# Four small stages of each layer are folded into their neighbours, and the front of the delta rule runs in one stage

### What is the reference?

```python
# each layer
h = modulated_rmsnorm(x)                       # 1280 x 1024
p = h @ w_in                                   # columns of the four groups
hyena(p[:, :768])                              # long convolution
q, k = axial_rope(q), axial_rope(k)            # windowed attention, latent tokens only
window_attention(q, k, v, sink)
s = q @ k.T * scale + rpb[row diff, col diff]  # neighbourhood attention, masked columns NEG
# gated delta rule
qkv = silu(depthwise_conv4(p[..., :768]))
q, k = l2norm(q) * HEAD_DIM ** -0.5, l2norm(k)
g = -exp(a_log) * softplus(a + dt_bias); beta = sigmoid(b)
o = forward(q, k, v, g, beta) + backward(q, k, v, g, beta)   # chunks of 64 tokens
y4 = rmsnorm(o, norm_g) * silu(gate)
x = x + gate_mod * (concat(y1, y2, y3, y4) @ w_out)
x = x + gate_mod2 * moe(modulated_rmsnorm(x))
```

### What does the change do?

Rotation and bias move into the projection stages: a hook after each group of products on TensorE, and one after every second group on VectorE. The bias stage's own loads go behind the first weights.

```diff
-def project(nc, g, st, tag, load, loads, groups):
+def project(nc, g, st, tag, load, loads, groups, pe_side, dve_side):
...
+            def copied(m):
+                pe.wait_ge(took[m % 2], m // 2 + 1)
...
                 mm.then_inc(group_ready, 1)
+                pe_side(pe, n, copied)
...
+                dve_side(dve, n)
...
+            def rotate(pe, n, copied):
+                if n == 0:
+                    pe.wait_ge(rope_loaded, 32)
+                for m, (f, c) in enumerate(spans):
+                    if groups_of[m] + 2 == n:
+                        copied(groups_of[m])
+                        wait(pe, tmp_ready, m - 1)
+                        nc.tensor.matmul(g.ps[:, 4 + m % 2, :], rot[:], qk[:, f, c * BANK:(c + 1) * BANK], start=True, stop=True).then_inc(rotated, 1)
+            def combine(dve, n):
+                if n == 0:
+                    dve.wait_ge(rope_loaded, 32)
+                    nc.vector.memset(zero[:], 0.0)
+                    dve.wait_ge(small_loaded, 32)
+                    nc.vector.tensor_scalar(sinks[:], sinks[:], -1.0, None, ALU.mult)
+                for m, (f, c) in enumerate(spans):
+                    if n - 2 <= groups_of[m] + 2 < n:
+                        cols = slice(c * BANK, (c + 1) * BANK)
+                        dve.wait_ge(rotated, m + 1)
+                        wait(dve, roped, m - 1)
+                        nc.vector.tensor_tensor(tmp[:, m % 2], g.ps[:, 4 + m % 2, :], rope[:, 1, cols], ALU.mult).then_inc(tmp_ready, 1)
+                        nc.vector.tensor_tensor(qk[:, f, cols], qk[:, f, cols], rope[:, 0, cols], ALU.mult).then_inc(scaled, 1)
+                        dve.wait_ge(tmp_ready, m + 1)
+                        dve.wait_ge(scaled, m + 1)
+                        nc.vector.tensor_tensor(qk[:, f, cols], qk[:, f, cols], tmp[:, m % 2], ALU.add).then_inc(roped, 1)
...
+                sp.dma_start(rope[:], g.t_rope.rearrange("i p n -> p i n")).then_inc(rope_loaded, 16)
+                sp.dma_start(rot[:], g.t_rot).then_inc(rope_loaded, 16)
                 sp.dma_start(w[:, :, 256:], wv[:, :, 256:]).then_inc(rest_loaded, 16)
...
-        with ExitStack() as early:
...
-            with nc.Block() as block:
...
-                @block.tensor
-                def _(pe):
-                    pe.wait_ge(rope_loaded, 32)
-                    for n, (f, c) in enumerate(spans):
-                        wait(pe, tmp_ready, n - 1)
-                        nc.tensor.matmul(g.ps[:, n % 2, :], rot[:], qk[:, f, c * BANK:(c + 1) * BANK], start=True, stop=True).then_inc(rotated, 1)
...
-                        nc.vector.tensor_tensor(qk[:, f, cols], qk[:, f, cols], tmp[:, n % 2], ALU.add).then_inc(roped, 1)
+                    feature_groups(g, [qk[:, f] for f in range(3)], lambda f, k: w[:, k, f * P:(f + 1) * P]) + token_groups(g, v, P, lambda k: w[:, k, 384:512]),
+                    rotate, combine)
...
-            with nc.Block() as block:
-                @block.sync
-                def _(sp):
-                    sp.dma_start(rpb[:], g.na_rpb[l].rearrange("h r c -> (h r) c")).then_inc(sel_loaded, 16)
-                    sp.dma_start(sel[:], g.t_na_sel).then_inc(sel_loaded, 16)
...
-                @block.tensor
-                def _(pe):
-                    pe.wait_ge(sel_loaded, 32)
...
-                    for n in range(8):
...
+            names = "rpb_loaded sel_loaded rpb_turned rpb_filled rpb_ready bias_ready bias_taken".split()
...
+                sp.dma_start(w[:, :, 0:2 * P], wv[:, :, 0:2 * P]).then_inc(first_loaded, 16)
+                sp.dma_start(rpb[:], g.na_rpb[l].rearrange("h r c -> (h r) c")).then_inc(rpb_loaded, 16)
+                sp.dma_start(sel[:], g.t_na_sel).then_inc(sel_loaded, 16)
+                sp.dma_start(w[:, :, 2 * P:], wv[:, :, 2 * P:]).then_inc(rest_loaded, 16)
+            def spread(pe, n, copied):
+                if n == 0:
+                    pe.wait_ge(rpb_loaded, 16)
+                    nc.tensor.transpose(g.ps[0:31, 6, 0:4 * NR], rpb[:], g.ident[0:4 * NR, 0:4 * NR]).then_inc(rpb_turned, 1)
+                if 1 <= n <= 8:
+                    m = n - 1
+                    if m == 0:
+                        pe.wait_ge(rpb_ready, 1)
+                        pe.wait_ge(sel_loaded, 16)
+                    wait(pe, bias_taken, m - 1)
+                    for i in range(8):
+                        ck = 8 * m + i
+                        mm = nc.tensor.matmul(g.ps[:, 4 + m % 2, i * 4 * NR:(i + 1) * 4 * NR], sel[:, ck * P:(ck + 1) * P], rpbT[:],
+                                              start=True, stop=True)
+                    mm.then_inc(bias_ready, 1)
...
+                    nc.vector.tensor_scalar(rpbT[0:31, :], g.ps[0:31, 6, 0:4 * NR], 1.0 / SCALE, None, ALU.mult).then_inc(rpb_ready, 1)
+                for m in range(max(n - 3, 0), min(n - 1, 8)):
+                    dve.wait_ge(bias_ready, m + 1)
+                    for rr in range(2):
+                        half = slice(rr * HD, (rr + 1) * HD)
...
+                            last = nc.vector.tensor_copy(bias[half, h, rr:rr + NR, 8 * m:8 * m + 8], src)
+                    last.then_inc(bias_taken, 1)
+                if n == 10:
                     dve.wait_ge(bias_taken, 8)
...
                         nc.vector.tensor_copy(inner[half, :, rr:rr + NA_KR, :], bias[half, :, 3 + rr:3 + rr + NA_KR, :])
...
-        with ExitStack() as early:
...
+                    + token_groups(g, v, 2 * P, lambda k: w[:, k, 512:768]), spread, place)
```

```diff
-def stage_gdn(nc, g, l):
...
+class MixInput:
...
+        self.w = st.sb("w_out", [P, KD, D])
+        self.gate = st.sb("gate", [P, NT, GW])
+        self.o_sum = st.sb("o_sum", [P, NT, GW])
...
+    def load(self, sp):
+        g, l = self.g, self.l
+        wv = g.w_out[l].rearrange("(k p) n -> p k n", p=P)
+        sp.dma_start(self.w[:, 0:2], wv[:, 0:2]).then_inc(self.w_loaded, 16)
+        sp.dma_start(self.w[:, 4:], wv[:, 4:]).then_inc(self.w_loaded, 16)
+        for s in range(2):
+            rows_of = g.w_out[l, 256 + s * P:256 + (s + 1) * P, :].rearrange("(r p) n -> p r n", p=HD)
+            sp.dma_start(self.w[s * HD:(s + 1) * HD, 2:4], rows_of).then_inc(self.w_loaded, 16)
...
+        s = g.yT[:, KD - 2:KD, :]
...
+            place_of = mi.w[:].rearrange("p k n -> p (k n)")
...
+            ab = part(NT, 16)
+            cum = part(3, P)
...
+                            sp.dma_start(wg[:], wv[:, :, GD0 + 3 * GW:]).then_inc(wg_loaded, 16)
+                            for i, src in enumerate((g.gdn_a_log, g.gdn_dt_bias)):
+                                sp.dma_start(al[:, i], src[l].rearrange("(o d) h -> o (d h)", o=1).to_broadcast([P, 8])).then_inc(al_loaded, 16)
+                            sp.dma_start(ng[:, 0], g.gdn_norm[l].rearrange("(o n) -> o n", o=1).to_broadcast([P, C])).then_inc(ng_loaded, 16)
+                            sp.dma_start(cum[:], g.tables["t_gd_cum"]).then_inc(masks_loaded, 16)
+                            for n in M:
+                                sp.dma_start(M[n][:], g.tables[f"t_{n}"]).then_inc(masks_loaded, 16)
...
+                    pool.memset(o_sum[:], 0.0)
+                    pool.wait_ge(ng_loaded, 16)
+                    pool.wait_ge(gate_taken, NT)
+                    x = gate[:].rearrange("p t (h n) -> p (t h) n", n=C)
+                    nc.gpsimd.tensor_tensor(x, x, ng[:].to_broadcast([P, 4 * NT, C]), ALU.mult)
...
-                    for f in range(6):
-                        project_tile(f)
-                        if f >= 1:
-                            turn_tile(f - 1)
-                    turn_tile(5)
-                    pe.wait_ge(wg_loaded, 16)
-                    for t in range(NT):
-                        for k in range(KD):
-                            mm = nc.tensor.matmul(g.ps[:, 7, t * 16:(t + 1) * 16], g.hT[:, k, t * P:(t + 1) * P],
-                                                  wg[:, k, GW:GW + 16], start=k == 0, stop=k == KD - 1)
-                    mm.then_inc(ab_ready, 1)
-                    for t in range(NT):
...
+                    def gates(t):
                         wait(pe, gate_taken, t - 1)
                         for k in range(KD):
-                            mm = nc.tensor.matmul(g.ps[:, 5 + t % 2, 0:GW], g.hT[:, k, t * P:(t + 1) * P],
-                                                  wg[:, k, 0:GW], start=k == 0, stop=k == KD - 1)
+                            mm = nc.tensor.matmul(g.ps[:, 5 + t % 2, 0:GC], g.hT[:, k, t * P:(t + 1) * P],
+                                                  wg[:, k, :], start=k == 0, stop=k == KD - 1)
                         mm.then_inc(gate_ready, 1)
...
+                    project_tile(0)
+                    for f in range(1, 4):
+                        project_tile(f)
+                        turn_tile(f - 1)
+                    pe.wait_ge(wg_loaded, 16)
+                    for t in range(3):
+                        gates(t)
+                    turn_tile(3)
```

(217 more changed lines are left out.)

217 lines of the change are left out of this document (48 added, 169 removed).

### Where does the old version spend its time?

One profiled execution on the slowest core, in us unless ns is written; L12 is line 12 of the kernel. 1 busy time (PEld: TensorE's weight loads), 2 busy tenths in 40 slices (PEclk: granted clock), 3 DMA queues, 4 the chain that ended last, 5 costly groups with the idle time before them and its releaser, 6 DMA issues. The chain is left out here.

```text
span 4782.6 us, 76357 instructions
## 1 busy us (share of the span) xinstructions
PE 3989.3 (83%) x30032; PEld 2463.0 (51%) x30033; DVE 1795.4 (38%) x3846; ACT 747.6 (16%) x1576; POOL 516.1 (11%) x592
## 2 busy tenths in 40 slices
PE   6998899958859899999736988898688778999991
PEld 2446675657754444444303456565677734444440
DVE  3334334256653411111154316053366634111116
ACT  2002122111111111111102003041111111111111
POOL 0000000011103311001130000000011123101003
PEclk7999899889989999999856997999799989999996
DMA  8000100030013336776294010000000033567746
GB/s 323 29 21 10 36 1 23 14 150 2 3 40 134 135 141 240 287 271 254 102 416 166 0 30 10 27 15 23 9 3 2 2 134 146 200 248 276 288 177 237
DMA packets 172127, 553.21 MB, mean 116 GB/s; under 512 B 43888, under 2 KB 75016, under 8 KB 140074
## 3 DMA queue, kind: packets, MB, share of 16 engines
q1 hardware_dynamic: 123498, 381.77, 22.0%
q0 software_dynamic: 27936, 93.38, 5.5%
q10 hardware_dynamic: 20448, 74.46, 3.8%
HBM read 448.68 MB, written 100.87 MB: 115 GB/s over the span
## 5 line engine op out<-in xcount | busy, mean ns | idle before, releaser
L2446 PE MATMUL ps<-wgu_ex,hT 128*128 x1696 | 754.6, 598 | 11.7 <-issue 8.9
L2446 PEld LDWEIGHTS ps<-wgu_ex,hT 128*128 128x128 f32 x1696 | 318.2, 193 | 373.1 <-issue 373.1
L2426 PE MATMUL ps<-wd_ex,hidT_moe 128*128 x848 | 381.7, 593 | 2.1 <-DVE hidT_moe L2520 2.1
L2514 DVE TENSOR_TENSOR hid_moe<-sg_moe,ps 128x256 f32<-128x256 f32 x106 | 44.6, 421 | 701.1 <-ACT sg_moe L2484 701.1
L1996 PE MATMUL ps<-w_mix,mixed 128*128 128x512 f32 x576 | 253.9, 600 | 38.7 <-DMA w_mix<-in_w_out 38.7
L2426 PEld LDWEIGHTS ps<-wd_ex,hidT_moe 128*128 128x128 f32 x848 | 153.2, 191 | 155.5 <-issue 155.5
L1235 PE MATMUL ps<-hT,w_gd 128*128 128x512 f32 (+1 forms) x576 | 212.3, 530 | 10.5 <-DMA w_gd<-in_w_in 10.5
L1996 PEld LDWEIGHTS ps<-w_mix,mixed 128*128 128x128 f32 x576 | 109.7, 193 | 172.0 <-issue 132.5
L521 PE MATMUL ps<-hT,w_hy 128*128 128x512 f32 (+1 forms) x480 | 197.1, 573 | 0.7 <-DMA w_hy<-in_w_in 0.7
L1586 PE MATMUL ps<-T_gd,LT_gd 64*64 64x64 f32 x3200 | 147.1, 238 | 55.1 <-DVE TT_gd L1816 30.6
L2506 DVE COPY y_moe<-ps 128x512 f32<-128x512 f32 x106 | 73.3, 691 | 302.5 <-PE ps L2426 302.5
(11 more groups left out here) (424 smaller groups left out, 6296.8 us busy)
## 6 DMA issues: line engine op xcount, KB each, us to landing
wgu_ex<-in_moe_gate SPq DMA_DIRECT2D x64, 1024.0 KB, 8.2
wgu_ex<-in_moe_up SPq DMA_DIRECT2D x64, 1024.0 KB, 10.6
wd_ex<-in_moe_down SPq DMA_DIRECT2D x64, 1024.0 KB, 12.5
y_dram<-y_moe ACTq DMA_DIRECT2D x106, 512.0 KB, 8.8
w_front<-in_w_ada SPq DMA_DIRECT2D x12, 2048.0 KB, 7.4
hT<-in_w_ada SPq DMA_DIRECT2D x12, 2048.0 KB, 16.5
y_dram<-zero_gd SPq DMA_DIRECT2D x32, 512.0 KB, 5.9
x_dram<-x_mix ACTq DMA_DIRECT2D x18, 512.0 KB, 2.6
```

Of the source, the lines that this page charges most:

```text
L2426: mm = nc.tensor.matmul(g.ps[:, 6 + half, :], hT[:, q, f, :], wd[:, bass.ds(place, 1), f, half * BANK:(half + 1) * BANK].rearrange("p o n ...
L2446: mm = nc.tensor.matmul(g.ps[:, 2 + q, :], xT[:, q, k, :], wgu[:, bass.ds(place, 1), :, k, :].rearrange("p o i n -> p (o i) n"), start=k = ...
L2514: nc.vector.tensor_tensor(hid[:, q], sg[:, q], g.ps[:, 2 + q, DE:], ALU.mult).then_inc(hid_ready, 1)
```

### What were the times without the change?

| what | before |
|---|---|
| measured time | 4787.27 us (4780.9 to 4789.29) |
| the profiled execution | 4784.66 us, span 4782.6 us |
| TensorE (PE) busy | 3989.3 us, 83% |
| VectorE (DVE) busy | 1795.4 us, 38% |
| ScalarE (ACT) busy | 747.6 us, 16% |
| GpSimd (POOL) busy | 516.1 us, 11% |
| granted TensorE clock, mean | 0.896 of full |
| layer 0: gates, columns of 256, 934 to 970 us | PE 36.00 us busy, clock 0.96 |
| layer 0: chunk loop, 1006.8 to 1396 us | 389.2 us |

### Faster or slower?

The edit saved 4.9% of the run time.

The changed kernel takes 4548.31 us, the median of 4 runs (4540.38 to 4555.41), against 4784.09 us for the kernel before beside it (4779.87 to 4789.29, 4 runs). The ratio is 0.9506, with a 95% interval of 0.9486 to 0.9526. The profiled execution took 4550.57 us.

The account below looks back on a forecast made before the run. TensorE was taken to bound the projection stages, with gaps between them. Removing 124 us a layer, 248 us in all, gave 4539 us; a few us for load contention made 4545 us, range 4510 to 4585 us.

Parts of the forecast that it names:

- Delta front: Front of the delta rule: 16-column products (34.5 us) go, norms and decays (36.8 us) hide behind value projection; 63 us saved.
- Finish and output weights: Start of the output projection: the stretch without its products shrinks to a chain of about 6 us; 29 us a layer saved.
- Rotation inside the window projection: Window projection: the 23 us rotation stretch goes, its six products moving into the projection; 15 us a layer saved.
- Bias inside the neighbourhood projection: Neighbourhood projection: 40 us go by an earlier start, 64 products and three bank waits come back; 17 us a layer saved.
- Chunk loop: Chunk loop: contention with the 4 MB weight load adds a few us.
- The strongest way to the slower side: Both attention projections and delta front: small products and waits keep TensorE at 1.2 GHz, about 5080 us; slower chance 0.02.

### Why was the prediction right, and where a step of it missed?

The forecast was 4545 us, within 4510 to 4585 us; the kernel took 4548.31 us (ratio to before 0.9506, 0.9486 to 0.9526). The main cause is time in which TensorE stood still, or ran small products at half clock, while other engines or a load worked alone. More than half of it lay in the front of the delta rule: 238.5 us became 171.0 us in layer 0 and 238.9 us became 170.9 us in layer 1, 135.5 us of the 233.8 by which the profiled span fell. The earlier starts of the output projection gave 72.4 us, the rotation 29.8, the bias 16.7; the chunk loops and the output projections took 22.6 back.

- **Delta front, 63 us a layer forecast, 67.5 and 68.0 measured.** The forecast was that 16-column products at half clock would go into the gate product, and norms and decays behind the value projection. Each part was shown by undoing it alone. With the norms, step sizes and decays in a stage of their own again the kernel took 4624.19 us, 76 us more; with the 16-column products apart from the gates again it took 4608.74 us, 60 us more. The value projection hid the norms almost for free: in layer 0 TensorE waits 13.6 us in the one front for the operands of the transposes, of which 7.3 us are the last tile's convolution and silu; in the kernel before it waited 16.6 us for them, 7.0 us of it for the last tile.
- **Finish and output weights, 29 us a layer forecast, 35 and 37.5 us to the first product, less 3 to 4 us in the projection.** Of the 39 and 41 us that held no output product, only the finish of the first tile was to be left: it was counted as 6 us and took 3.9 us. With the weights loaded at the projection's head again its first product came 12 us later in each layer, and the kernel took 4560.44 us. The finish of the tiles beside the products wasn't undone alone; what carries its share is the time between the same first instructions in the two traces.
- **Rotation inside the window projection, 15 us a layer forecast, 15.0 and 14.8 measured.** It wasn't undone alone; the same two traces carry it.
- **Bias inside the neighbourhood projection, 17 us a layer forecast, 7 and 10 us measured: this is the step that missed.** The projection's start came 40 and 41.5 us earlier, as forecast (no run undid that alone), but the projection then took 33 and 32 us more, where the forecast left room for 23: 14 us for the 64 small products at full clock and three waits of 2.5 us for VectorE to copy a PSUM bank, which make 21.5 us. The waits were three of 2.2 to 2.4 us, and the small products took 17 us in layer 0 (16 us where the clock stayed full). What the sum left out is that each wait also lowered the clock of the large products behind it: a group of 16 records took 9.63 us where it takes 7.13. With four PSUM banks in place of two, which takes the waits away and nothing else, the stretch lost 15.6 and 14.6 us and the kernel took 4508.18 us.
- **Chunk loop, "a few us" added for the 4 MB load, 12.1 us longer in layer 0 and 3.0 in layer 1.** A cost shows in layer 0 alone, where the load stands ahead of 16 MB of zero fill. DMA runs at its full share there in both kernels (410 to 415 GB/s before, 414 to 416 after), but for longer with the load. In the stretch that lost most (52.0 us, from the second to the third pair of chunks; 42.3 before), TensorE's clock was 0.79, where it was 0.97 before, and it stopped in the midst of unbroken rows of products for 9.6 us in all (up to 3.1 us at a time) with nothing in the trace that it waited for, where such stops were 6.5 us before. Why more DMA brings these stops stays open. With the load moved out of the loop layer 0's loop took 386.0 us, and 388.6 before; with the load in it, it took 392.3 to 400.7 us in four kernels with the same loop, so 12 us is the upper end and 4 us the lower. In layer 1 the same kernels took 382.8 to 389.3 us, and 3.0 us is within that spread.
- The strongest way to the slower side that the forecast named, a clock that stays low through both attention projections and the delta front, appeared in part in one of them: the granted clock was 0.92 in the neighbourhood projection (0.98 before), and 0.97 in the window projection and 0.95 in the delta front (0.99 and 0.96 before).

The misses lie on both sides and cancel in part: over both layers the front gained 9.5 us more than forecast and the output 7 us more, the bias 17 us less, and the chunk loop cost some 10 us more. The forecast also started from 4787.27 us for the kernel before, whose median beside the changed one was 4784.09. That the total came within 4 us of the forecast is partly luck.

### What carries over to other kernels?

Look for the stretches in which the bounding engine has almost no work and ask whose work ends them: what needs only early results can run beside a later projection, and weights can land before their stage begins. Price a short wait inside a dense row of products as the wait and the slower products behind it: three waits of about 2.3 us, each with 2 us of small products behind it, cost 15 us a layer here. Products with few columns that share their stationary operand with a wide product belong in the wide one.

### What did the runs show of the hardware beyond that?

Through a row of products 16 columns wide the clock stayed at 0.50 to 0.52 for 33 to 34 us, without a pause in the row and even behind a projection at 0.94; products 60 columns wide in runs of 2 us between large ones kept full clock, at 0.12 us a record, where 28 us of them after an idle time had run at 0.50, at 0.21 us a record.

GpSimd's product of the gates by the norm weight stopped VectorE. The timeline of the changed kernel:

```profile
869.81 5.65 POOL L1277 TENSOR_TENSOR gate_gm<-gate_gm,w_out_gm 128x2560 f32<-128x2560 f32 x1 [124.86 <-ACT gate_gm L1362]
869.85 0.19 PEld L1286 LDWEIGHTS ps<-hT,w_gd 128*128 128x128 f32 x1 [0.24 <-issue]
870.03 5.48 DVE L1453 TENSOR_SCALAR w_out_gm<-w_out_gm 128x80 f32<-128x80 f32 x1
```

An operation on 80 columns that took 0.20 us before took 5.48 us, and ended with GpSimd's. It cost no time: VectorE had the step sizes ready at 879.5 us, and TensorE was in the value projection until 882.7 us. In layer 0's output projection the squares of 256 columns took 2.56 us in the seven tiles in which they began while a GpSimd product ran (one such product ended at 1363.02 us, the squares beside it at 1363.30 us), and 0.42 to 0.43 us in the three in which GpSimd was idle when they began. The Trainium skill states on its page "SBUF — State Buffer", under "Who interferes with whom", that VectorE and GpSimd share a pair of ports by an exclusive lock, which VectorE takes with two inputs in SBUF or in a two-port mode, and that the one that comes second waits for the whole instruction of the other. By that rule the operation on 80 columns ends when GpSimd's ends, and the trace agrees: 875.51 us and 875.46 us.
